# Fill matmuls of an RWKV-7 scan put in other places, with four reordered pieces of vector and scalar work

### What is the reference?

```python
r, k, v = xr @ w_r, xk @ w_k, xv @ w_v          # xr, xk, xv: x mixed with its predecessor
g = jax.nn.sigmoid(xg @ g1) @ g2
def step(state, inp):                           # scanned over the 256 tokens
    r_t, w_t, k_t, v_t, a_t, b_t = inp
    sa = einsum('bhij,bhj->bhi', state, a_t)
    state = state * w_t + sa[..., None] * b_t + v_t[..., None] * k_t
    return state, einsum('bhij,bhj->bhi', state, r_t)
...
return ((group_norm(y) + bonus) * g) @ w_o
```

### What does the change do?

The table `FILL` is new: it has no `state1` place any more, and the same number of units (136) is spread over other places, among them `outer2` and `value`, which are new. The places `outer4` and `inner5` move behind the products and value part that followed them. In the boundary from one projection to the next VectorE makes the low half of an operand (`tail`) ahead of the next `mix`, and ScalarE makes an operand's high half right after the split of the same chunk. ScalarE's copies of finished fill blocks (`keep`) stand elsewhere. VectorE's last two `bonus` steps stand earlier, and `blank(1)`, the clearing of the second group's buffer, moves from ahead of the slots into the first slot.

```diff
--- before.py
+++ after.py
@@ -55,16 +55,15 @@
 LATE = GROUPS - EARLY
 TURNS = [("value", 4), ("value", 5), ("gate", 0), ("gate", 1), ("value", 6), ("value", 7)] + [("gate", g) for g in range(2, GROUPS)]
 UNITS = {"value": KT * TT, "gate": 2 * TT}
-SOME = {"state1": 2, "inner3": 1, "outer3": 2, "outer4": 2, "inner5": 3, "outer5": 4}
 FILL = (
-    {"inner1": 3, "outer1": 2, "inner2": 2, "state1": 3, "inner3": 2, "outer3": 3, "outer4": 2, "inner5": 3, "outer5": 4},
-    SOME,
-    {"state1": 1, "inner3": 1, "outer3": 2, "outer4": 2, "inner5": 4, "outer5": 4},
-    SOME,
-    SOME,
-    {"state1": 2, "inner3": 2, "outer3": 3, "outer4": 2, "inner5": 3, "outer5": 4},
-    {"inner1": 2, "outer1": 2, "inner2": 2, "state1": 4, "inner3": 2, "outer3": 4, "outer4": 4, "outer5": 4},
-    {"inner1": 4, "outer1": 2, "inner2": 2, "state1": 2, "inner3": 2, "outer3": 2, "inner4": 2},
+    {"inner1": 2, "outer1": 2, "inner2": 2, "outer2": 2, "inner3": 2, "outer3": 2, "inner5": 4, "outer5": 5, "value": 3},
+    {"inner3": 2, "outer3": 2, "inner4": 1, "inner5": 3, "outer5": 4, "value": 2},
+    {"inner3": 2, "outer3": 2, "inner4": 2, "inner5": 4, "outer5": 4},
+    {"inner3": 2, "outer3": 2, "inner4": 1, "inner5": 3, "outer5": 4, "value": 2},
+    {"inner3": 2, "outer3": 2, "inner4": 1, "inner5": 3, "outer5": 4, "value": 2},
+    {"inner3": 2, "outer3": 2, "inner4": 1, "inner5": 4, "outer5": 5, "value": 3},
+    {"inner1": 1, "outer1": 2, "inner2": 2, "outer2": 2, "inner3": 3, "outer3": 3, "inner4": 3, "outer4": 3, "outer5": 4},
+    {"inner1": 4, "outer1": 2, "inner2": 2, "outer2": 2, "inner3": 2, "outer3": 2, "inner4": 2},
 )
 LEVELS = 6
 HEADS = 16
@@ -820,7 +819,7 @@
                                       start=False, stop=False, skip_group_check=True)
                 return last
 
-            def state(g, c, aside=None):
+            def state(g, c):
 
                 def entering(a, c):
                     t, u = c // 2, c % 2
@@ -845,8 +844,6 @@
                         last = mm(ps[half(h), 4 + 2 * a + c % 2, at:at + CHUNK], MQ[half(h), a, 2 - c, half(1)], S[half(h), a, c - 1],
                                   start=False, stop=False, skip_group_check=True)
                     last.then_inc(q["s_made"], 1)
-                    if a and aside:
-                        aside()
 
             turn = [0, 0]
 
@@ -899,9 +896,8 @@
                 between("inner2")
                 outer(s, 2)
                 if old:
-                    state(s - 1, 1, lambda: between("state1"))
-                else:
-                    between("state1")
+                    state(s - 1, 1)
+                between("outer2")
                 inner(s, 3)
                 if old:
                     state(s - 1, 2)
@@ -915,18 +911,19 @@
                     transposes_of(s + 1)
                 between("inner4")
                 outer(s, 4)
-                between("outer4")
                 if more:
                     products(s + 1, 0)
+                between("outer4")
                 inner(s, 5)
-                between("inner5")
                 if more:
                     products(s + 1, 1)
                     value_part(s + 1, 0)
+                between("inner5")
                 outer(s, 5)
                 between("outer5")
                 if more:
                     value_part(s + 1, 1)
+                between("value")
                 if s + 2 < GROUPS:
                     decays(s + 2)
 
@@ -1169,9 +1166,7 @@
                     c = (n * NJ + NJ - 1) * CJ + RING
                     for g in range(CJ):
                         split_hi(c + g, (c + g) // RING, 1)
-                        if g:
-                            operand_hi(n + 1, g - 1)
-                    operand_hi(n + 1, CJ - 1)
+                        operand_hi(n + 1, g)
                     evacuate(n * NJ * CJ, NJ - 1, dst)
 
             for g in range(KT // KC):
@@ -1270,20 +1265,20 @@
                 outer(s, 2)
                 if s == 7:
                     keep_gate(5)
-                if s in (0, 5):
-                    keep({0: 4, 5: 6}[s])
                 outer(s, 3)
                 if s:
                     outputs(s - 1)
+                if s in (0, 2, 5):
+                    keep({0: 4, 2: 5, 5: 6}[s])
                 if s == 7:
                     keep_gate(6)
                 if more:
                     turned(s + 1, 0)
                 outer(s, 4)
-                if s in (2, 6):
-                    keep({2: 5, 6: 7}[s])
                 if more:
                     turned(s + 1, 1)
+                if s == 6:
+                    keep(7)
                 if s == 2:
                     keep_gate(0)
                 if more:
@@ -1553,9 +1548,9 @@
 
                 for g in range(CJ):
                     split_lo(n * NJ * CJ - CJ + RING + g, 1, g % RING)
-                    mix(n, m, g)
                     if g:
                         tail(n, g - 1)
+                    mix(n, m, g)
                 tail(n, CJ - 1)
 
             for g in range(CJ):
@@ -1569,7 +1564,7 @@
             for b, asides in enumerate((parts_of(2), parts_of(3), [lambda: bonus(0), lambda: None, lambda: bonus(1)])):
                 splits(NJ * CJ, b, asides)
             splits_and_mix(2, 3)
-            for b, asides in enumerate(([lambda: None, lambda: None, lambda: bonus(2)], [lambda: bonus(3)])):
+            for b, asides in enumerate(([lambda: bonus(2), lambda: None, lambda: bonus(3)], [])):
                 splits(2 * NJ * CJ, b, asides, 4 if b < SOLID - 1 else 2)
 
             def blank(g):
@@ -1675,7 +1670,6 @@
                 masked_products(0, a)
             for a in range(2):
                 first_block(0, a)
-            blank(1)
             for s in range(GROUPS):
                 more = s + 1 < GROUPS
 
@@ -1687,6 +1681,8 @@
                 norm(0)
                 outer(s, 1)
                 norm(1)
+                if s == 0:
+                    blank(1)
                 inner(s, 2)
                 if s:
                     transitions(s - 1, 1)
```

### What did one profiled run look like?

The page is one execution under the profiler, slowest core; times in us unless marked ns, Lnnn a source line. Parts: engine busy times, 40 slices in busy tenths (PEclk is TensorE's granted clock), DMA queues, the critical chain, the costliest instruction groups (busy, mean ns, idle before and its releaser), DMA issues.

```text
span 2559.6 us, 39758 instructions
## 1 busy us (share of the span) xinstructions
PE 2472.3 (97%) x15566; PEld 2030.9 (79%) x15566; DVE 1429.0 (56%) x1747; ACT 1073.6 (42%) x1328; POOL 151.4 (6%) x206
## 2 busy tenths in 40 slices
PE   7999999989999999999999999869999999999997
PEld 5788778877788888888887888758788888888886
DVE  4798557676644444454446444455744444444545
ACT  3454344443444444443334444443444444443332
POOL 1000235430000000000000000010000000000000
PEclk9999999999999999999999999989999999999998
DMA  6566411155666666666665666416566666666664
GB/s 222 168 193 202 133 40 36 40 194 173 197 188 189 188 189 189 188 188 192 195 192 190 204 191 195 149 43 194 164 192 187 190 188 189 189 188 222 190 196 131
DMA packets 224917, 440.78 MB, mean 172 GB/s; under 512 B 13472, under 2 KB 23744, under 8 KB 223712
## 3 DMA queue, kind: packets, MB, share of 16 engines
q1 hardware_dynamic: 220672, 415.29, 53.6%
q0 software_dynamic: 4128, 23.83, 2.8%
HBM read 436.96 MB, written 2.10 MB: 172 GB/s over the span
## 4 chain that ended last, share of the span: by engine, by line
PE 92%; DVE 5%; ACT 1%; issue 1%; DMA 0%; POOL 0%; DVEq 0%; ACTq 0%; POOLq 0%
PE ps L568 26%; PE ps L570 26%; PE ps L569 26%; PE ps L875 2%; PE ps L757 1%; PE ps L1021 1%; PE ps L767 1%; DVE wlo L1448 1%; PE ps L993 1%; PE ps L655 1%; PE ps L724 1%; PE ps L673 1%; DVE alo L1821 1%; PE ps L662 1%; PE ps L865 1%
## 5 line engine op out<-in xcount | busy, mean ns | idle before, releaser
L1097 ACT CAST whi<-raw 128x1024 fp32r<-128x1024 f32 x756 | 794.0, 1052 | 1170.5 <-PE ps L570 1124.1
L1448 DVE TENSOR_TENSOR wlo<-raw,whi 128x1024 fp32r<-128x1024 f32 x541 | 660.7, 1227 | 613.5 <-ACT whi L1097 611.7
L568 PE MATMUL ps<-whi,ahi 128*128 128x512 f32 x2300 | 899.5, 391 | 13.7 <-DVE wlo L1448 8.9
L570 PE MATMUL ps<-whi,alo 128*128 128x512 f32 x2300 | 895.2, 389 | 0.0
L569 PE MATMUL ps<-wlo,ahi 128*128 128x512 f32 x2300 | 894.9, 389 | 0.0
L568 PEld LDWEIGHTS ps<-whi,ahi 128*128 128x128 f32 x2300 | 431.8, 188 | 107.9 <-issue 18.8
L570 PEld LDWEIGHTS ps<-whi,alo 128*128 128x128 f32 x2300 | 431.7, 188 | 90.2
L569 PEld LDWEIGHTS ps<-wlo,ahi 128*128 128x128 f32 x2300 | 431.9, 188 | 88.9 <-issue 0.7
L1767 DVE TENSOR_TENSOR wlo<-raw,whi 128x1024 fp32r<-128x1024 f32 x218 | 266.7, 1224 | 294.9 <-ACT whi L1097 294.9
L568 PE MATMUL ps<-whi,hThi 128*128 128x512 f32 x672 | 261.6, 389 | 0.0
L570 PE MATMUL ps<-whi,hTlo 128*128 128x512 f32 x672 | 261.5, 389 | 0.0
(11 more groups left out here) (275 smaller groups left out, 1738.9 us busy)
## 6 DMA issues: line engine op xcount, KB each, us to landing
raw<-w_gate SPq DMA_DIRECT2D x176, 512.0 KB, 3.6
raw<-w_up SPq DMA_DIRECT2D x176, 512.0 KB, 3.6
raw<-w_down SPq DMA_DIRECT2D x176, 512.0 KB, 4.1
raw<-w_k SPq DMA_DIRECT2D x32, 512.0 KB, 4.6
raw<-w_r SPq DMA_DIRECT2D x32, 512.0 KB, 4.4
raw<-w_v SPq DMA_DIRECT2D x32, 512.0 KB, 3.7
raw<-w_o SPq DMA_DIRECT2D x32, 512.0 KB, 4.7
raw<-kv_k SPq DMA_DIRECT2D x32, 512.0 KB, 4.1
```

What stands on the lines that cost most here:

```text
L568: mm(o, hi[:, k, tok], whi[:, s, k2, :], start=(k == 0), stop=False)
L570: last = mm(o, lo[:, k, tok], whi[:, s, k2, :], start=False, stop=(k == kt - 1))
L1097: nc.scalar.copy(whi[:, s], raw[:, s]).then_inc(hi_done, 1)
L1448: V.tensor_tensor(wlo[:, s], raw[:, s], whi[:, s].bitcast(F32), ALU.subtract).then_inc(split_done, 1)
```

### How fast was the old version?

| what | value |
|---|---|
| median of 3 runs | 2561.55 us (2560.02 to 2562.44) |
| the profiled execution | 2561.55 us, span 2559.6 us |
| granted TensorE clock, mean | 0.989 |
| TensorE matmul busy | 2472.3 us, 97% of the span |
| VectorE busy | 1429.0 us, 56% |
| ScalarE busy | 1073.6 us, 42% |
| GpSimd busy | 151.4 us, 6% |

### Did it help?

Slower: a run takes 1.3% more time than it did.

The changed kernel takes 2594.95 us (median of 4 runs, 2594.19 to 2595.08) against 2560.84 us for the kernel before in the same session: ratio 1.0132, 95% interval 1.0114 to 1.0149, 34 us slower. The forecast was 2558.8 us. The profiled span grew from 2559.6 to 2591.0 us, by 31.4 us.

What follows compares the result with a forecast made beforehand. TensorE was taken to bound the kernel everywhere the change acts, with only its idle time inside the slots to win. The terms -2.8 - 1.0 + 1.0 = -2.8 us gave about 2558.8 us, within 2553.8 to 2563.5 us.

Steps and rivals of the forecast that it cites:

- Ahead of the slots nothing is to be had.: Boundary into the v projection: TensorE busy 40.00 of 40.00 us, so new helper orders and earlier `bonus` only give room.
- 7.1 us of waits of TensorE: Slots: three rows of TensorE waits, 3.4 + 1.9 + 1.8 us, are all that can be won, 0.28% of the time.
- the new cover ahead of `decays`: Slots: `value` place, filled in five of six slots where `decays` waited for ScalarE's copy, should save about 2.8 of 3.4 us.
- the last state step: Slots, L828: the second unit at `inner3` should take some 1.0 us of this step's wait.
- the lost cover in the middle of the first state step: Slots 1 to 5: losing `state1`, which covered VectorE's transition of the second pair, counted as 1.0 us lost.
- The forecast's rival: Slots: state step waits fully for VectorE, about 1 us in five slots; waits move on; 2566.8 us; slower by over 0.2%: 0.09.
- The chance of 0.09: Whole kernel: chance given to a time slower by over 0.2%; within 0.2% got 0.62, faster by over 0.2% 0.29.
- a unit less at that place costs 0.4 us: `state1`, slot 2 against slot 3: 28.40 against 28.00 us; nine units gone make 3.6 us, mostly hidden by longer `inner3`, shorter tails.

### Why was the prediction wrong?

**The main cause.** More than half of the 34 us was lost at the two boundaries between projections, by a loop across engines. With both orders changed there and nothing else, the kernel took 2579.43 us against 2561.25 before, 18.2 us more. ScalarE splits a weight chunk and, in the changed kernel, next makes the high half of the operand that VectorE mixes only after it has finished the low part of the same chunk. The next split stands behind that in ScalarE's program order. So each chunk passes through ScalarE, VectorE and ScalarE again before the next may start: 4.26 us for a chunk for which TensorE takes 2.72 us. In the old order the high half made behind a split was that of the former chunk, whose mix was already done, and nothing had to be waited for. Put into the kernel before one at a time, ScalarE's order cost 6.7 us (loop of 3.65 us) and VectorE's nothing; with both, VectorE's `tail` (the low half of the operand), 0.60 us, stands inside the loop. Of the 18.2 us, 13.2 were waits of TensorE for the chunks; the granted clock, 0.97 instead of 1.00 over 110 us around the two boundaries, is at most 3.3 us of the rest by estimate.

**"Ahead of the slots nothing is to be had."** This is the step that failed. The slots are the eight group inversions, and the boundaries lie ahead of them. It was argued from TensorE's busy time, 40.00 us of 40.00 across a boundary, that a new order of the helpers could only give them room. A full engine shows that its helpers keep up; it does not show by how much, or that they will in another order. The trace before had the numbers: ScalarE waited 1.15 us per chunk for TensorE, and VectorE's work for one came to 2.53 us of the 2.72. Adding up the durations in that trace along the waits of the changed order (split 1.05, low part 1.22, `tail` 0.69, `mix` 0.88, high half 0.62 us) gives 4.46 us, well over 2.72; the changed kernel's trace shows 4.26, since neighbours on an engine overlap a little in the records.

**The clearing in slot 0 was not priced at all.** The forecast had no term for `blank(1)`. Moved alone into the first group's inversion it cost 5.6 us. Ahead of the slots VectorE did it while TensorE had twenty fill units (matmuls of other work) to run; in slot 0 it stands between a transpose and the next mask, both on the way of the inversion, and TensorE waited 4.0 us in that kernel (4.4 in the full change). In the full change 2.5 of the 5.2 us that the clearing takes are its four copies standing beside GpSimd's work of that slot (3.14 us where they took 0.63). With the clearing alone moved slot 0 grew by 6.35 us, and the other 2.35 us are the clock. Behind the wait TensorE was granted 0.50 of its clock from 313 to 316 us and 0.62 from 316 to 320 us: about 2 us of work at 0.50 and 4 us at 0.62 make an estimated loss of 2.5 us. In the full change it was granted 0.56 from 332 to 336 us. So it ran mostly at the lower of its two levels, 1.2 instead of 2.4 GHz, where it had been at 1.00 throughout slot 0 before. The Trainium skill, "TensorE: Matmul & The Clock Gate", section "Part 1: The HAM clock gate (the "warmup" mystery)", says that a gate passes only part of the clock's pulses, by how busy the engine has been of late; the fall of the granted clock behind an idle stretch agrees.

**The waits filled fell as forecast, the costs of the same move did not come out.** The forecast called 7.1 us of waits of TensorE all that can be won; three smaller ones, 2.1 us in the same stretch, were left out of that, and 1.9 of the 7.1 us are hardly touched (1.8 after). Neither decided the outcome. The forecast gave 2.8 us for the new cover ahead of `decays` and 1.0 us for the last state step; the waits fell by 2.8 us (3.4 to 0.6) and 1.2 us (1.8 to 0.6). Against this it put 1.0 us for the lost cover in the middle of the first state step. This term was mis-sized: VectorE's transition of the second pair now shows as 6.7 us of waits over slots 1 to 7, 0.8 before, about 1 us in each of slots 2 to 6 and 1.5 us in slot 7. And one cover was missed: with the place `inner5` moved behind the second pair's products, they come before ScalarE has copied their operand, about 0.9 us in each of slots 0 to 5 (1.7 us in slot 2), 6.3 us in all. What is left of the change without the boundary orders and the clearing cost 7.3 us; with just these two covers put back it took 2561.04 us against 2561.25 before. So the new table, with these covers kept, is worth nothing that can be measured (interval of the ratio 0.9989 to 1.0008, some 2 to 3 us either way): in that trace the waits ahead of `decays` are still down to 0.6 us, but those of the state steps, `outer` and `products` are above the ones before.

**A slower case was thought of, but only in the slots.** The forecast's rival was a loss in the slots alone, with the state step waiting for VectorE in full, 2566.8 us; the change without the boundary orders and the clearing ran at 2569.0 us, near it. The chance of 0.09 for any slower kernel was too low on this ground alone, since the forecast itself had measured, by comparing slots, that a unit less at that place costs 0.4 us and multiplied out 3.6 us, and then wrote off all but 1.0 of it without a row that showed where it would be hidden.

**The sum.** 18.2 + 5.6 + 7.3 = 31.1 us of 34.1; the 3 us between lie within the intervals of the four ratios (0.0070 + 0.0020 + 0.0025 = 0.0115, where the whole change was measured at 0.0114 to 0.0149), and were not followed further.

### What carries over to other kernels?

When the order of work on a helper engine changes, write the new order as a loop per tile, from one instruction back to itself through every wait on the other engines, and compare its length with what the bottleneck takes for a tile; that the bottleneck is full says nothing about it. Work moved out of a stretch where it was hidden has to be priced at its new place, with what stands behind it in program order. Filler in a dependent chain is bought and sold at the waits: ask of every place that is emptied what it covered, as carefully as of every place that is filled.

### What did the hardware show?

VectorE's four copies of the clearing, the same instructions with the same shapes, took 0.63 us while GpSimd computed nothing and 3.14 us (2.78 in the kernel with the clearing alone moved) while GpSimd ran its own tensor operations, a factor of five. One by one, in the changed kernel, the last three of the copies and the last two of GpSimd's instructions are

```profile
326.22 1.30 DVE L1578 COPY a2t<-big 128x128 f32<-128x128 f32 x1
327.44 1.30 DVE L1578 COPY a2t<-big 128x128 f32<-128x128 f32 x1
328.66 0.21 DVE L1578 COPY a2t<-big 128x128 f32<-128x128 f32 x1
```

```profile
326.18 1.26 POOL L464 TENSOR_TENSOR big<-big 128x512 f32<-128x512 f32 x1
327.39 1.26 POOL L464 TENSOR_TENSOR big<-big 128x512 f32<-128x512 f32 x1
```

Each held copy ends 0.1 us behind a GpSimd instruction (327.52 against 327.44 us, 328.74 against 328.65 us), and the last one, with GpSimd done, takes 0.21 us. In the kernel with the clearing alone moved, two copies of 1.28 and 1.30 us end in the same way 0.1 us behind GpSimd's two, and the last takes 0.21 us. So a copy was not slowed in part; it stood until the GpSimd instruction beside it was over. The Trainium skill, "GPSIMD Engine Reference", section "1. Specifications", has GpSimd share its SBUF interfaces with VectorE, with contention for VectorE's two-port modes and for instructions with two SBUF inputs; the rows agree that these copies are held up. The two memsets ahead of them, 0.91 us each, ran as fast beside GpSimd as without it. No run moved GpSimd's work out of the way; that it is the cause is read from these ends, which match in both kernels.
